# A layer kernel's side work re-planned around its matmuls, with x for the residual loaded in 32 by 32 blocks and turned by VectorE

## The chip, the cores and the metric

The kernel runs on one core of one Trainium2 chip. The metric is the device time of one execution in microseconds (us): the median of three runs, which for the kernel before is 998.66 us (996.66 to 998.80).

## What is computed

One layer of a sequence model, in float32, on 512 prompt tokens and 8 x 4 sample tokens (544 columns in all) of width 1024:

```
xn   = rmsnorm(x) ;  proj = xn @ w_in + b_in        # 4,000+ columns, then 3 x 1024 gates
o_gla  = chunked gated linear attention (4 heads)
o_m    = mLSTM: causal conv of mu -> silu -> q, k ; chunked recurrence with state C, n, m
o_r    = RG-LRU: causal conv of rx -> two block-diagonal gates -> linear scan, times gelu(ry)
mix  = sum over the 3 branches of sigmoid(gate) * (o_branch @ w_branch)
x    = x + mix @ w_out                              # the residual that needs x itself
u    = rmsnorm(x) @ w_up ; causal conv, gelu(u_a) * u_b
y    = rmsnorm_f(x + (...) @ w_down)                # written token by token
```

The new states of every recurrence and convolution are outputs too.

## The kernel before

**Layout and units.** Activations lie transposed: features on the 128 partitions, the 544 tokens along the free axis, as two halves of 272. Every weight matrix is cut into tiles of 128 output columns, and one such tile is a *unit*. Units are numbered: 0 the small gates, 1 to 8 q, k, v, 9 to 12 `mu`, 13 to 16 `rx`, 17 to 20 `ry`, 21 to 24 `gg`, 25 to 28 `mo`, 29 to 52 the 24 gate-and-branch units, 53 to 60 `w_out` (the first is `U_OUT`), 61 to 104 `w_up`, and 105 to 120 `w_down`, two units for each of eight output tiles. Precision comes from splitting: weights and activations are each held as a high part and a remainder, and `gemm` (line 588) makes three passes, so an ordinary unit is 8 x 3 x 2 = 48 matmuls of 128x272, and a gate-and-branch unit 48 and then 24.

**Engines.** SyncE (SP) loads weight tiles into two slots of `stage`; ScalarE copies a slot into `whi` (line 1083, 1092 or 1536) as soon as the unit two before is multiplied; GpSimd subtracts to give `wlo` (line 519; in the `w_up` stage VectorE does it); TensorE multiplies; ScalarE moves the result out (`evac`, `gate`). TensorE begins a unit only when its `wlo` is there and the result two units before has left PSUM.

**The plan.** The recurrences run beside the matmuls, in short steps. `plan(u, part, ...)` (lines 311 to 355) hangs steps on unit `u`: part 1 lies between the gate matmuls and the branch matmuls of a unit, part 0 after the unit. Every engine walks the same plan in the same order and does its own share of each step. So a step's place decides what is queued behind it on each engine. The steps that matter here:

- `rows` (line 1684): a chain of small VectorE operations on 4 partitions, begun by six memsets (1686 to 1691), for which TensorE's `rowt` at unit 9 waits.
- `rgc`, `rg`, `rgd` (1856, 791, 1281, 1864): the RG-LRU convolution, gates on TensorE (805) and ScalarE (1287 to 1296), and the scan on VectorE (1872 to 1890). The four groups stand at units 24, 26, 28 and 30. `rt[0]` and `rt[1]` hold the convolved rows in turn.
- `cs`, `csn` (783, 1816, 1260): the last inputs of both convolutions turned and stored; at unit 27. `rg(2)` on TensorE waits for their copies.
- `mconv`, `msilu`, `mqk` (1892, 1306, 816): the mLSTM convolution, its silu and q, k; at units 29 to 33.
- `rh` (809): turns the last states of the scan; it waits for the last `rgd` (`or` at 4) and stands in part 1 of unit 32.
- `mA`, `mB`, `mC`, `sH`, `sI`, `mout`, `mfin` (830 to 921): the mLSTM recurrence, one step for each half unit from unit 34 on. The sample heads are `sH` (turn the state) and `sI` (use it), with VectorE's update (1995 to 2005) between one `sI` and the next `sH`.

**x for the residual.** After branch `om` is ready, SP loads x as tokens by features in two transfers (lines 455, 456). Between units 53 and 54 TensorE turns it in 40 transposes (976 to 981) and VectorE copies them to `xt` (2073), two PSUM pairs in turn. Then come three memsets (2074 to 2076), of which the last raises `ssa`; SP waits for that before it loads `fraw` (463), the old states of the FFN convolution, in blocks of 128 bytes, and only then goes on with `w_out`. `residual` (2078) adds `w_out`'s result, and TensorE waits for its first step (`x1`) before the unit after the next.

**The end.** The eight `w_down` tiles give `yb`, turned back to tokens by `by_token` (1017), scaled by the gain (2182), squared (1516) and summed (2176). After the last tile come its transposes, the sum over features (1052), a square root (1544), a reciprocal, the scaling of five token tiles on VectorE and ScalarE (2215, 1549), and the stores.

Of the kernel before, what the change touches and what calls it, by code (L numbers as in the profile page):

```python
# [7 lines left out]
F32 = mybir.dt.float32  # L8
# [80 lines left out]
def layer(nc, io):  # L89
    ctx = ExitStack()  # L90
    with ctx:
# [222 lines left out]
        plan(1, 0, ("a2", 0))  # L314
        plan(3, 0, ("decays", 0))
# [30 lines left out]
        seq += [[("mA", NMC)]]  # L346
# [5 lines left out]
        seq += [[("m3", NMC), ("mout", 0), ("mfin", 0)]]  # L352
# [9 lines left out]
        def _(sp):  # L362
# [70 lines left out]

            for n in range(3):
                gates = tiles(w_in, C_GATE + GATE_OF[n] * D_MODEL, KD)
                rows_ = BRANCH_ROWS[n]
                outs = w_branch[rows_:rows_ + 512, :].rearrange("(k p) (m c) -> m p k c", p=P, c=P)
                u0 = U_GB + KD * n

                def pair_of_units(i):  # L440
                    for r in range(2):
                        slot = (u0 + r) % 2
                        free_stage(i * 2 + (u0 + r))
                        load(slot, one(gates, i * 2 + r), KT_IN)
                        sp.dma_start(stage[:, slot, KT_IN:KT_GB], one(outs, i * 2 + r)).then_inc(s(f"branch{slot}"), 16)

                done = 0
                if n == 2:
                    done = 2
                    for i in range(done):  # L450
                        pair_of_units(i)

                    sp.wait_ge(s("om"), 1)
                    sp.wait_ge(s("ch_out"), 64)
                    sp.dma_start(xp2[:], io["x_prompt"][0].rearrange("(t p) d -> p t d", p=P)).then_inc(s("late_in"), 16)
                    sp.dma_start(xs2[:], io["x_sample"].rearrange("b t d -> (b t) d")).then_inc(s("late_in"), 16)
                with sp.Fori(done, KD // 2) as i:
                    pair_of_units(i)
            load_all(U_OUT, tiles(w_out, 0, KD), 4, KT_IN)
# [43 lines left out]
        def _(pool):  # L503
# [77 lines left out]
        def _(pe):  # L581
# [29 lines left out]
            def start():  # L611
# [179 lines left out]
            def v_rg(i):  # L791

                pe.wait_ge(s("xc"), i + 1)
                if i == 0:
                    pe.wait_ge(s("bd_in"), 64)
                    pe.wait_ge(s("ss_new"), 2)
# [3 lines left out]
                if i == 2:  # L800
                    pe.wait_ge(s("state_rows"), 2)
                for w in range(2):
                    for r in range(2):
                        n = CONVM // 2
                        ins = mm(bank(4 + 2 * w + r)[:, 0:n], bd[:, w, i, :], rt[i % 2][:, r * n:(r + 1) * n],  # L805
# [120 lines left out]
            parts = {"a2": v_a2, "csn": nothing, "decays": nothing, "rgc": nothing, "mconv": nothing, "rgd": nothing, "rows": nothing, "rowst": nothing, "smp": nothing, "rowt": v_rows, "gprep": nothing, "gA": v_gA, "gB": v_gB, "gd": v_gd, "gfin": nothing,  # L926
# [90 lines left out]
            def by_token(r):  # L1017

                for t in range(5):
                    n = P if t < 4 else TS  # L1020
                    ins = tr(pair(2 + r)[0:n, t * P:(t + 1) * P], yb[:, r, t * P:t * P + n], P)
                ins.then_inc(s("y_tr"), 1)

# [11 lines left out]
            with pe.Fori(0, KD // 2 - 1) as i:  # L1035
                for r in range(2):

                    pe.wait_ge(s("x2"), i * 2 + (r + 1))
                    down(i * 2 + (r + 2), 0, r)
                    down(i * 2 + (r + 2), 1, r)  # L1040
                    pe.wait_ge(s("x2"), i * 2 + (r + 2))
                    pe.wait_ge(s("y_gain"), i * 2 + (r + 1))
                    by_token(1 - r)
            pe.wait_ge(s("x2"), KD)
            pe.wait_ge(s("y_gain"), KD - 1)
            by_token(1)

# [1196 lines left out]
```

## Time and profile before

| | |
|---|---|
| median of three runs | 998.66 us |
| the profiled execution, its own time | 999.17 us |
| its span, first to last instruction | 997.5 us |
| mean granted TensorE clock, share of full speed | 0.988 |
| TensorE busy | 970.6 us, 7540 matmuls |
| VectorE, ScalarE, GpSimd busy | 581.0, 410.6, 261.3 us |
| DMA, mean over the span | 90 GB/s |

The span and the execution's own time differ by 1.7 us, which lies around the instructions. Busy times are sums over an engine's instructions. PE stands for TensorE, DVE for VectorE, ACT for ScalarE, POOL for GpSimd, and a "q" behind a name for that engine's own queue. Starts are in us from the start of the span. A bracket `[2.32 <-DVE row L1721]` says how long the engine sat idle before the instruction and what ended that.

### The profile page before, as it was taken

How to read it: one execution, taken by the hardware profiler on the slowest of the kernel's cores; microseconds unless marked ns; L12 is line 12 of the kernel's file. 1: busy time of each engine (PE TensorE's matmuls, PEld its weight loads, DVE VectorE, ACT ScalarE, POOL GpSimd, SP SyncE). 2: the span in 40 equal slices, each digit the busy share in tenths (PEclk: the TensorE clock that was granted, in tenths of full speed). 3: DMA queues.
4: the chain of work that ended last, by engine and by line, in shares of the span. 5: the costliest groups of instructions: out<-in, count | busy, mean ns of one | idle time of the engine just before them, and what ended most of it. 6: DMA issues, size and time to landing. Idle time of an engine off the chain costs nothing.

```text
span 997.5 us, 19222 instructions
## 1 busy us (share of the span) xinstructions
PE 970.6 (97%) x7540; PEld 950.2 (95%) x7540; DVE 581.0 (58%) x904; ACT 410.6 (41%) x588; POOL 261.3 (26%) x147
## 2 busy tenths in 40 slices
PE   9999999998989999899999999999999999999995
PEld 8998999898979999898999999999999999999995
DVE  5585234359864456975545677776777777313132
ACT  6642333467654564223332344444444444212121
POOL 2543322234222221322432420110000010233330
PEclk9998999999999999998999999999999999999998
DMA  5335223244133122535223422332222233532222
GB/s 148 84 87 137 65 64 83 62 106 126 48 86 84 41 76 55 159 95 183 68 72 59 104 85 85 89 95 89 84 84 84 84 91 94 131 93 83 81 58 89
DMA packets 172016, 89.58 MB, mean 90 GB/s; under 512 B 13662, under 2 KB 169956, under 8 KB 171967
## 3 DMA queue, kind: packets, MB, share of 16 engines
q1 hardware_dynamic: 154341, 79.16, 28.6%
q10 hardware_dynamic: 17626, 9.74, 3.6%
q8 instruction: 35, 0.57, 0.2%
q14 instruction: 14, 0.11, 0.0%
HBM read 82.29 MB, written 6.32 MB: 89 GB/s over the span
## 4 chain that ended last, share of the span: by engine, by line
PE 84%; DVE 9%; ACT 3%; issue 2%; ACTq 0%; DMA 0%; POOL 0%; DVEq 0%; POOLq 0%
PE ps L597 73%; PE ps L586 2%; PE ps L615 1%; PE ps L826 1%; PE ps L656 1%; PE ps L908 1%; PE ps L805 1%; DVE rt L1881 1%; PE ps L622 0%; DVE bc L1650 0%; DVE gv L1849 0%; PE ps L846 0%; DVE orl L1890 0%; DVE mq L2010 0%; PE ps L752 0%
## 5 line engine op out<-in xcount | busy, mean ns | idle before, releaser
L519 POOL TENSOR_TENSOR wlo<-stage,whi 128x1024 fp32r<-128x1024 f32 (+2 forms) x77 | 229.0, 2974 | 479.3 <-ACT whi L1083 365.3
L597 PE MATMUL ps<-xh,whi 128*128 128x272 f32 x1536 | 324.0, 292 | 0.0
L597 PE MATMUL ps<-xh,wlo 128*128 128x272 f32 x1536 | 319.0, 289 | 0.0
L597 PE MATMUL ps<-xl,whi 128*128 128x272 f32 x1536 | 318.5, 289 | 0.0
L597 PEld LDWEIGHTS ps<-xh,whi 128*128 128x128 f32 x1536 | 243.8, 190 | 3.5 <-issue 1.3
L597 PEld LDWEIGHTS ps<-xl,whi 128*128 128x128 f32 x1536 | 243.2, 190 | 0.0
L597 PEld LDWEIGHTS ps<-xh,wlo 128*128 128x128 f32 x1536 | 241.5, 190 | 0.0
L1083 ACT ACTIVATE whi<-stage 128x1024 fp32r<-128x1024 f32 (+2 forms) x59 | 72.5, 1230 | 172.6 <-PE ps L597 146.3
L1092 ACT ACTIVATE whi<-stage 128x1024 fp32r<-128x1024 f32 (+1 forms) x54 | 59.9, 1109 | 142.8 <-PE ps L597 138.2
L570 POOL COPY up<-fst 128x16 f32 (+1 forms) x44 | 25.6, 584 | 229.2 <-DVE ca L2129 226.4
L2129 DVE SCALAR_TENSOR_TENSOR ca<-up,par,ca 128x560 f32<-128x560 f32 x88 | 70.3, 799 | 6.1 <-DVE ca L2129 3.2
L597 PE MATMUL ps<-hh,whi 128*128 128x272 f32 x352 | 73.6, 290 | 0.0
L597 PE MATMUL ps<-hl,whi 128*128 128x272 f32 x352 | 72.6, 287 | 0.0
L597 PE MATMUL ps<-hh,wlo 128*128 128x272 f32 x352 | 72.6, 287 | 0.0
L2119 DVE TENSOR_TENSOR wlo<-stage,whi 128x1024 fp32r<-128x1024 f32 (+1 forms) x44 | 54.7, 1243 | 10.0 <-ACT whi L1092 6.9
L2169 DVE TENSOR_TENSOR yb<-xt,ps 128x544 f32<-128x544 f32 x8 | 5.8, 721 | 88.2 <-PE ps L597 88.2
L597 PEld LDWEIGHTS ps<-hl,whi 128*128 128x128 f32 x352 | 55.5, 188 | 0.0
L597 PEld LDWEIGHTS ps<-hh,whi 128*128 128x128 f32 x352 | 54.9, 188 | 0.1
L597 PEld LDWEIGHTS ps<-hh,wlo 128*128 128x128 f32 x352 | 55.0, 188 | 0.0
L2109 DVE TENSOR_TENSOR up<-ps,rstd 128x272 f32<-128x272 f32 x44 | 19.4, 441 | 53.0 <-PE ps L597 53.0
L1482 ACT ACTIVATE ca<-up,par 128x560 f32<-128x560 f32 x44 | 37.7, 856 | 4.0 <-DVE up L2111 2.6
L1422 ACT ACTIVATE sg<-ps,par 128x544 f32<-128x544 f32 x24 | 17.2, 715 | 49.2 <-PE ps L597 44.0
(424 smaller groups left out, 1336.7 us busy)
## 6 DMA issues: line engine op xcount, KB each, us to landing
stage<-w_in SPq DMA_DIRECT2D x52, 512.0 KB, 3.9
stage<-w_up SPq DMA_DIRECT2D x44, 512.0 KB, 3.7
stage<-w_down SPq DMA_DIRECT2D x16, 704.0 KB, 4.5
stage<-w_branch SPq DMA_DIRECT2D x24, 256.0 KB, 4.2
stage<-w_out SPq DMA_DIRECT2D x8, 512.0 KB, 4.0
ch<-state_mlstm_C ACTq DMA_DIRECT2D x4, 512.0 KB, 4.1
s_mlstm_C<-ch ACTq DMA_DIRECT2D x4, 512.0 KB, 3.4
xp<-x_prompt SPq DMA_DIRECT2D x1, 2048.0 KB, 9.0
```

Of the source, the lines that this page charges most:

```text
L519: pool.tensor_tensor(wlo[:, slot, 0:kt], stage[:, slot, 0:kt], whi[:, slot, 0:kt].bitcast(F32), ALU.subtract).then_inc(s("lo"), 1)
L570: pool.tensor_copy(fsam(row[:, FPW:PADF])[:, :, 0:FW - 1], fs).then_inc(s("pads"), 1)
L586: return nc.tensor.transpose(out, in_, ident[0:k, 0:k])
L597: ins = mm(dst[:, r, :], w[:, slot, k0 + k, :], x(k)[:, r * HT:(r + 1) * HT], start=first and k == 0 and q == 0, stop=last and k == n - 1 ...
L615: mm(bank(b)[:, 256:384], ident[:], ident[:], start=True, stop=True)
L1083: func(whi[:, slot, 0:kt], stage[:, slot, 0:kt], ACT.Copy).then_inc(s("hi"), 1)
L1092: func(whi[:, slot, 0:kt], stage[:, slot, 0:kt], ACT.Copy).then_inc(s("hi"), 1)
L1422: func(split(sg[:]), halves(0), ACT.Sigmoid, bias=col).then_inc(s("gate_ev"), 1)
L1482: func(ca[:, r, 0:CONVF], up[:, r, 0:CONVF], ACT.Identity, scale=par[:, bass.ds(j + (P_FW + NF * r), 1)], bias=par[:, bass.ds(j + (P_FB + ...
L2109: v.tensor_tensor(row[:, FW - 1:FW - 1 + HT], src[:, 0, :], rstd[:, 0:HT], ALU.mult)
L2119: v.tensor_tensor(wlo[:, slot, 0:kt], stage[:, slot, 0:kt], whi[:, slot, 0:kt].bitcast(F32), ALU.subtract)\
L2129: v.scalar_tensor_tensor(out=out, in0=row[:, t:t + CONVF], scalar=par[:, bass.ds(j + (P_FW + 2 * NF * t + NF * r), 1)], in1=out, op0=ALU.m ...
```

## The change

In the order of the work:

1. Unit 0's high and low parts are made for the 68 columns in use. At the start, one scaling on ScalarE and two on VectorE move behind other work, and TensorE waits for them later.
2. The memsets of `rows` become a step of their own, `rowc`, at unit 2.
3. `rgc` for all four groups moves to units 15 to 18 and writes in place into `rx`; the copies of last inputs for `rx` go with it.
4. `mconv`, `msilu` and `cs` move to units 21 to 23, into four buffers, and `mcv` lies elsewhere. `rh` moves to part 1 of unit 31, `mprep` and `mqk` one unit earlier.
5. The mLSTM steps begin at unit 33 with one empty slot after `mA(NMC)` and one before the last.
6. x for the residual comes in 36 transfers of 32 by 32 blocks (128 bytes a row), among the last weight loads, and VectorE turns it with eight block transposes. TensorE's 40 transposes go.
7. The last `w_down` tile is made half by half, and the end of the work on each half begins on its own.

```diff
         plan(1, 0, ("a2", 0))
+        plan(2, 0, ("rowc", 0))
...
-        plan(16, 0, ("rgc", 0))
-        plan(17, 0, ("rgc", 1))
+        for i in range(4):
+            plan(U_RX + 2 + i, 0, ("rgc", i))
         plan(21, 0, ("gelu", 0))
-        plan(22, 0, ("csn", 0))
+        plan(21, 0, ("csn", 0), ("mconv", 0), ("mconv", 1))
+        plan(22, 0, ("cs", 0), ("cs", 1), ("mconv", 2), ("mconv", 3), ("msilu", 0), ("msilu", 1))
+        plan(23, 0, ("msilu", 2), ("msilu", 3))
...
-        plan(27, 0, ("cs", 0), ("cs", 1))
-        plan(29, 0, ("mconv", 0))
         plan(30, 1, ("rg", 3))
         plan(30, 0, ("rgd", 3))
-        plan(31, 0, ("msilu", 0), ("msilu", 1), ("mconv", 1), ("mconv", 2), ("mconv", 3))
-        plan(32, 1, ("rh", 0), ("msilu", 2), ("msilu", 3), ("mprep", 0))
-        plan(32, 0, ("mqk", 0))
-        plan(33, 1, ("mqk", 1), ("mqk", 2))
-        plan(33, 0, ("mqk", 3))
-        slots = [(u, p) for u in range(34, U_GB + 2 * KD) for p in (1, 0)]
+        plan(31, 1, ("rh", 0))
+        plan(31, 0, ("mprep", 0), ("mqk", 0))
+        plan(32, 1, ("mqk", 1), ("mqk", 2))
+        plan(32, 0, ("mqk", 3))
+        slots = [(u, p) for u in range(33, U_GB + 2 * KD) for p in (1, 0)]
...
-        seq += [[("mA", NMC)]]
+        seq += [[("mA", NMC)], []]
...
-        seq += [[("m3", NMC), ("mout", 0), ("mfin", 0)]]
+        seq += [[], [("m3", NMC), ("mout", 0), ("mfin", 0)]]
...
+            def tokens_in(k):
+
+                for a in range(4):
+                    part = io["x_prompt"][0].rearrange("(j t) (k a f) -> k a t j f", t=32, a=4, f=32)[k, a]
+                    dst = xq[32 * a:32 * a + 32, k, 0:SEQ].rearrange("p (j f) -> p j f", f=32)
+                    sp.dma_start(dst, part).then_inc(s("late_in"), 16)
+                if k < 4:
+                    part = io["x_sample"].rearrange("b t (k a f) -> a (b t) k f", a=4, f=32)[k]
+                    sp.dma_start(xq[32 * k:32 * k + 32, :, SEQ:T], part).then_inc(s("late_in"), 16)
...
+            sp.wait_ge(s("om"), 1)
+            for q in range(4):
+                unit_in(2 + q // 2, q % 2)
+                tokens_in(q)
+            for q in range(2):
+                free_stage(U_OUT + q)
+                load((U_OUT + q) % 2, one(tiles(w_out, 0, KD), q), KT_IN)
+                tokens_in(4 + 2 * q)
+                tokens_in(5 + 2 * q)
+            load_all(U_OUT + 2, tiles(w_out, 2 * P, KD - 2), 2, KT_IN)
...
                 if i == 0:
                     pe.wait_ge(s("bd_in"), 64)
-                    pe.wait_ge(s("ss_new"), 2)
+                    pe.wait_ge(s("state_rows"), 2)
                     pe.wait_ge(s("t3_copied"), NCH + 1)
                 else:
                     pe.wait_ge(s("rg_copied"), i)
-                if i == 2:
-                    pe.wait_ge(s("state_rows"), 2)
...
-            pe.wait_ge(s("late_in"), 32)
             pe.wait_ge(s("state_rows"), 5)
             pe.wait_ge(s("m3_copied"), NMC + 1)
-            for j in range(KD):
-                if j >= 2:
-                    pe.wait_ge(s("xt"), j - 1)
-                for t in range(4):
-                    tr(pair(2 + j % 2)[:, t * P:(t + 1) * P], xp2[:, t, j * P:(j + 1) * P], P)
-                tr(pair(2 + j % 2)[:, SEQ:T], xs2[:, j * P:(j + 1) * P], TS).then_inc(s("xt_tr"), 1)
...
+            m = KD - 1
+            pe.wait_ge(s("x2"), m - 1)
+            down(m, 0, 1)
+            pe.wait_ge(s("lo"), m * 2 + LO_UP0)
+            down_half(0, 0, KT_DOWN).then_inc(s("half_mm"), 1)
+            pe.wait_ge(s("x2"), m)
+            pe.wait_ge(s("y_gain"), m - 1)
+            by_token(0)
+            down_half(1, 0, 2)
+            pe.wait_ge(s("x2"), m + 1)
+            pe.wait_ge(s("y_gain"), m)
+            by_token(1, range(2))
+            down_half(1, 2, 3)
+            pe.wait_ge(s("yss"), m)
+            pe.wait_ge(s("ysq"), m + 1)
+            pe.wait_ge(s("y_gain"), m + 1)
+            token_sums(4, range(2))
+            down_half(1, 5, KT_DOWN - 5).then_inc(s("gemm"), 1)
+            pe.wait_ge(s("x2"), m + 2)
+            pe.wait_ge(s("y_gain"), m + 2)
+            by_token(1, range(2, 5))
+            pe.wait_ge(s("ysq"), m + 2)
+            token_sums(0, range(2, 5))
...
             dve.wait_ge(s("stored"), 4)
+            dve.wait_ge(s("late_in"), 576)
             for j in range(KD):
-                dve.wait_ge(s("xt_tr"), j + 1)
-                v.tensor_copy(xt[:, j, :], pair(2 + j % 2)[:, 0:T]).then_inc(s("xt"), 1)
+                v.transpose(xt[:, j, :], xq[:, j, :]).then_inc(s("xt"), 1)
+            dve.wait_ge(s("xt"), KD)
             v.memset(up[:, :, 0:FW - 1], 0.0)
             v.memset(fraw[:], 0.0)
             v.memset(ssa[:], 0.0).then_inc(s("ssa"), 1)
```

## Rows read from the trace of the kernel before

**Rows 1.** The page's head: the span.
```profile
span 997.5 us, 19222 instructions
```
**Rows 2.** Timeline of PE around three waits: start, duration, instruction, idle before it.
```profile
85.68 0.65 PE L586 MATMUL ps<-ident,big 100*128 100x100 f32 x5 [2.32 <-DVE row L1721]
...
240.01 3.73 PE L805 MATMUL ps<-rt,bd 128*128 128x284 f32 x8 [2.68 <-ACT rout L1263]
...
285.80 0.47 PE L826 MATMUL ps<-mcv,wq 128*128 128x272 f32 x1 [3.07 <-issue]
```
**Rows 3.** Who waited for whom, PE from 399 to 453: total, times, longest.
```profile
PE ps L586 <- DVE ch L2005: 2.7, 2, 2.0
PE ps L586 <- DVE ti L1949: 1.7, 1, 1.7
PE ps L908 <- issue: 0.9, 2, 0.7
PE ps L908 <- DVE kwb L1987: 0.4, 1, 0.4
```
**Rows 4.** The chain that ended last: start, duration, matmuls.
```profile
88.14 8.44 PE ps L597 x48
...
453.82 80.32 PE ps L597 x624
...
540.52 46.89 PE ps L597 x372
...
967.83 16.59 PE ps L597 x132
```
**Rows 5.** Windows: PE, PEld, DVE, ACT, POOL busy, PEclk, DMA share, GB/s.
```profile
282.00:286.00 4.00, 0.93 (x7) 0.74 (x7) 3.86 (x7) 3.22 (x5) 0.00 (x0) 1.00 0.05 11
454.00:456.00 2.00, 2.00 (x11) 2.00 (x10) 1.20 (x1) 1.50 (x4) 1.32 (x1) 0.50 0.50 152
```
**Rows 6.** Timeline of DVE from 67 to 80, the chain of `rows`.
```profile
67.98 0.51 DVE L1686 MEMSET big<- 128x544 f32 x1
...
79.23 2.51 DVE L1711 CAST rraw<-row 4x544 fp32r<-4x544 f32 x1
```
**Rows 7.** Timelines of ACT, DVE and PE around units 28 to 31.
```profile
242.06 0.70 ACT L1179 ACTIVATE mo<-ps,par 128x544 f32<-128x544 f32 x1
...
260.74 0.74 ACT L1287 ACTIVATE rt<-ps,par 128x568 f32<-128x568 f32 x1 [0.65 <-PE ps L805]
...
268.67 3.34 DVE L1881 COPY rt<-sml 128x8 f32<-128x8 f32 x1
...
274.86 3.90 DVE L1890 TENSOR_TENSOR orl<-rt,orh 128x544 fp32r<-128x544 f32 x1
...
269.55 0.41 PE L597 MATMUL ps<-ogh,whi 128*128 128x272 f32 x2
```
**Rows 8.** Timelines of DVE and ACT around `w_out`, 530 to 589.
```profile
530.65 2.00 DVE L2067 TENSOR_TENSOR ml<-mix,mh  x1 [0.83 <-ACT mh L1449]
...
544.81 0.73 DVE L2086 TENSOR_TENSOR ssa<-ssa,hp 128x544 f32<-128x544 f32 x1 [0.89 <-ACT hp L1460]
...
548.51 2.42 DVE L2086 TENSOR_TENSOR ssa<-ssa,hp 128x544 f32<-128x544 f32 x1 [0.92 <-ACT hp L1460]
...
587.69 1.63 DVE L2100 STREAM_TRANSPOSE fst<-fraw 128x1408 f32<-128x1408 f32 x1
...
553.60 1.06 ACT L1092 ACTIVATE whi<-stage 128x1024 fp32r<-128x1024 f32 x1 [4.55 <-DMA stage<-w_out]
```
**Rows 9.** SP's queue: the first `w_out` loads, and the transfers into `fraw`.
```profile
506.31 26.32 SPq L374 DMA_DIRECT2D stage<-w_out  x4
...
L463 SPq DMA_DIRECT2D fraw<-state_ffn_conv x4: 635/641/660, 543.4 to 545.4; - x4
...
DMA to landing us min/median/max: 3.9/4.7/5.2
```
**Rows 10.** ACT's queue: the last store.
```profile
991.50 0.36 ACTq L1071 DMA_DIRECT2D y_prompt<-ytok  x1
```

More of the change, by code:

```diff
@@ L163, in layer @@
         pm = at("pm", [P, 4, PADM], o)
-        xs2 = at("xs2", [TS, D_MODEL], o)
         o += RXB
         w0 = o
-        mcv = at("mcv", [P, H, T], o)
+        mcv = at("mcv", [P, H, T], rest + 4 * TB)
         mk = at("mk", [P, H, T], o + 4 * TB)
@@ L438, in _, with unit_in @@
                 u0 = U_GB + KD * n
-                def pair_of_units(i):
-                    for r in range(2):
[L442 to L459, printed above, removed]
+                def unit_in(i, r):
+                    slot = (u0 + r) % 2
+                    free_stage(i * 2 + (u0 + r))
+                    load(slot, one(gates, i * 2 + r), KT_IN)
+                    sp.dma_start(stage[:, slot, KT_IN:KT_GB], one(outs, i * 2 + r)).then_inc(s(f"branch{slot}"), 16)
+                with sp.Fori(0, KD // 2 if n < 2 else 2) as i:
+                    for r in range(2):
+                        unit_in(i, r)
+            sp.wait_ge(s("om"), 1)
[8 more added lines that the diff above has]
+            load_all(U_OUT + 2, tiles(w_out, 2 * P, KD - 2), 2, KT_IN)
             sp.wait_ge(s("ssa"), 1)
@@ L1015, in down, with by_token @@
                      first=half == 0, last=half == 1).then_inc(s("gemm"), 1)
-            def by_token(r):
-                for t in range(5):
+            def by_token(r, tiles=range(5)):
+                for t in tiles:
                     n = P if t < 4 else TS
@@ L1022, in by_token, with token_sums, down_half @@
                 ins.then_inc(s("y_tr"), 1)
+            def token_sums(b, tiles):
+                for t in tiles:
+                    n = P if t < 4 else TS
+                    mm(bank(b)[0:n, t:t + 1], yss[:, t * P:t * P + n], ones[:, 0:1], start=True, stop=False)
+                    ins = mm(bank(b)[0:n, t:t + 1], ysq[:, t * P:t * P + n], ones[:, 0:1], start=False, stop=True)
+                ins.then_inc(s("ss_mm"), 1)
+            def down_half(r, k0, n):
+                slot = (U_DOWN + 1) % 2
+                for k in range(k0, k0 + n):
+                    for q, (w, x) in enumerate(((whi, hh), (whi, hl), (wlo, hh))):
+                        ins = mm(halves(1)[:, r, :], w[:, slot, k, :], x[:, KT_DOWN + k, r * HT:(r + 1) * HT],
+                                 start=False, stop=k == KT_DOWN - 1 and q == 2)
+                return ins
             for m in range(2):
@@ L1562, in then, with conv @@
                 dve.wait_ge(s("dve_step"), done[0])
-            def conv(out, row, n, taps, w, b):
+            def conv(out, row, n, taps, w, b, last=lambda ins: ins):
                 then(v.tensor_scalar(out, row[:, 0:n], w(0), b, ALU.mult, ALU.add))
@@ L1571, in conv @@
                         then(ins)
-                return ins
+                return last(ins)
             v.memset(stage[:, 0, 0:KT_IN], 0.0).then_inc(s("cleared"), 1)
@@ L1605, in _ @@
                     v.tensor_copy(par[:, P_G1:P_G1 + KD], bank(7)[:, 128:128 + KD]).then_inc(s("gain"), 1)
+            for t in range(2, 4):
+                half = xtok[:, t, D_MODEL // 2:D_MODEL]
+                v.tensor_scalar(half, half, mstat[:, 5 + t:6 + t], None, ALU.mult).then_inc(s("scaled1"), 1)
             dve.wait_ge(s("gain"), 1)
@@ L2033, in nothing @@
                 pass
-            parts = {"a2": v_a2, "csn": v_csn, "decays": nothing, "rgc": v_rgc, "mconv": v_mconv, "rows": v_rows, "rowst": nothing, "smp": v_smp, "rowt": v_rowt, "gprep": v_gprep, "gA": v_gA, "gB": v_gB, "gd": v_gd, "gfin": v_gfin,
+            parts = {"a2": v_a2, "csn": v_csn, "decays": nothing, "rgc": v_rgc, "rowc": v_rowc, "mconv": v_mconv, "rows": v_rows, "rowst": nothing, "smp": v_smp, "rowt": v_rowt, "gprep": v_gprep, "gA": v_gA, "gB": v_gB, "gd": v_gd, "gfin": v_gfin,
                      "cs": nothing, "rg": nothing, "rgd": v_rg, "rh": nothing, "gelu": nothing, "mprep": v_mprep, "msilu": nothing, "mqk": v_mqk, "mA": v_mA, "mB": v_mB,
@@ L2219, in _shapes @@
+            v.reciprocal(fstat[0:TS, 4:5], fstat[0:TS, 4:5]).then_inc(s("y_rstd"), 1)
+            dve.wait_ge(s("y_rstd"), 2)
+            dve.wait_ge(s("y_gain"), KD + 2)
+            for t in (2, 4):
+                out_scaled(t)
 def _shapes():
```

175 lines of the change are left out of this document (100 added, 75 removed).

## The prediction

> **What bounds it now.** I read the page first, then the chain of waits, then TensorE's timeline. The span is 997.5 us [rows 1] against 999.17 us for the execution itself and a median of 998.66: the sum below is made against 999.17, and 0.5 us is taken off for the median. The chain is TensorE from end to end. In the steady stretches a matmul takes 16.59/132 = 0.126 us, so a unit of 48 takes 6.0 us [rows 4]. Only what removes TensorE's own work, its waits, or the slow clock after a wait can shorten this kernel.
>
> The reader should see four places where TensorE stops or does avoidable work. It waits 2.32 us for the `rows` chain, 2.68 us for the copies of `cs`, and 3.07 us before the first `mqk` [rows 2]. Between 399 and 453 it waits 2.7 + 1.7 + 0.9 + 0.4 = 5.7 us in six pieces [rows 3]. Between the chain's piece that ends at 453.82 + 80.32 = 534.1 and the one that begins at 540.5 it turns x: 6.4 us [rows 4]. And from the last gemm's end at 967.83 + 16.59 = 984.4 to the span's end are 13.1 us.
>
> **The clock** makes some waits dearer. After the wait before 85.68 the next unit takes 8.44 us where 6.0 is usual: 2.4 us lost [rows 4]. After the waits that end at 452 the granted clock is 0.50, the 1.2 GHz level, in 454 to 456; but within 282 to 286, where the 3.07 us wait lies, it stays 1.00 [rows 5]. So a wait of some 2 to 3 us may or may not cost 2.4 more.
>
> **The change, part by part.** Times are on the axis of the kernel before.
>
> *Start.* 68 instead of 128 columns shorten two passes; ScalarE's moved scaling takes their place ahead of the second `xh`. No wait of TensorE between its first instruction and 85.68 is listed, since warm-up matmuls fill it. Zero; between 0.5 less and 0.7 more.
>
> *`rowc`.* The chain sheds its memsets, 2.9 us from 67.98 [rows 6], which at unit 2 lie beside GpSimd's pass. But the cast at 79.23 took 2.51 us for 544 elements, where an add of the same length takes 0.73 [rows 6, 8]: VectorE waited for GpSimd, whose passes are timed by ScalarE and the gemms, not by this chain. Starting earlier, the chain meets an earlier pass, and I expect the same cast behind the same pass. I take 0.3 us of gain. The bounds are 0 and 4.7, the whole wait with its slow clock.
>
> *`cs`, `rgc`, `mconv`, `msilu` moved.* The convolutions fill VectorE's idle time ahead of `gfin`; if they ran over, `rg(0)` on ScalarE would wait (it now waits for `mcv`). TensorE still makes the 8 transposes of `cs`, now after unit 22, so everything behind shifts by 1.0 us and gets it back at unit 27. The wait for `rout` (2.68, and 8 matmuls in 3.73 us) goes. What is late next is ScalarE: unit 29 needs all of `evac`, which ended at 242.06 + 0.70 = 242.8 [rows 7]. That chain, ScalarE's gates and VectorE's scan in turn, loses the `cs` copies (about 2.5 us) and starts 1.0 later. So TensorE begins unit 29 about 1.5 us earlier, then waits for gate 0, whose ScalarE work also sits behind `rg(2)`. At unit 30 I take nothing gained, 1.5 either way.
>
> *`rh` one unit earlier.* Here a wait is added. In the kernel before, from ScalarE's first gate of `rg(3)` at 260.74 to the end of `orl` at 274.86 + 3.90 = 278.8 are 18.0 us, and `rh` in unit 32 met it with nothing to spare. Now `rh` stands where unit 31 goes from gate to branch, which TensorE reached at 269.55 [rows 7], 9 us earlier. Since TensorE stops there, the next weight pass on GpSimd is not released, and `orl` needs some 0.7 us instead of 3.90: ready at 275.6. TensorE waits 6.0 us. Behind it are queued the branch of unit 31, `mqk`, and with `gemm` 31 ScalarE's next `whi`. In return the 3.07 us wait goes, since the copy it waited for is already done. After 6 us of standing still I count one clock drop, 2.4 us. Together 5.3 us lost. The bounds: 3.0 of waiting without a drop, if VectorE's copy at 268.67 (3.34 us for 8 elements, behind GpSimd [rows 7]) slips ahead, so nothing lost; or two drops and the chain 1.5 late, 9 lost.
>
> *mLSTM slots.* `sH` now follows `sI` after a gate (6 us) and precedes it by a branch (3 us). The 2.7 us waits for `ch` lay where `sH` came 3 us after `sI`. The last step gets an extra 9 us after `sI(3)`, which covers `head_out` and the last `ch`. All 5.7 us go, and with the last two waits the drop at 454, 2.4 us. Gain 8.1. Between 4, if `sI` 3 us after `sH` waits for ScalarE's `cts` copy, and 9.5.
>
> *x for the residual.* TensorE sheds 6.4 us. VectorE is free at 530.65 + 2.00 = 532.65 and turns eight tiles: 1.63 us for 1408 columns gives 0.65 for 544, so 5.3 us, to 537.9. The three memsets take 2.0, to 539.9, and `residual` 0.7 after the gemm that now ends at 540.1. The next unit starts at 540.9: 0.8 us of wait. GpSimd makes a weight pass in this time. An add with both inputs in SBUF takes 2.42 instead of 0.73 us when it meets one [rows 8]. No row shows a transpose meeting one: it costs 0, as the memsets do, or 2.4. I take 0, for a transpose reads one tensor, at one element per cycle. The Trainium skill (SBUF — State Buffer, Who interferes with whom) says that a VectorE instruction with one SBUF input outside the two-port modes does not contend with GpSimd. By it the sum keeps its 0; without it the other end would add 2.4.
>
> Then SP. Before, the load of `w_out`'s fifth tile stood behind the wait for `ssa` and the four `fraw` transfers, and ScalarE waited 4.55 us for it, until 553.60 [rows 8], with some 2 us to spare before TensorE. `ssa` now comes 3.3 us earlier and TensorE 5.6 earlier: 0.9 us of wait. Net 6.4 - 0.8 - 0.9 = 4.7 gained, between 2.3 and 5.6.
>
> The blocks themselves: 36 transfers, 32 of 512 blocks and 4 of 256, each block 128 bytes. SP spends 0.64 us on each [rows 9], 3 us behind each weight load, every 9 us: hidden. The nearest price is `fraw`: 2816 such blocks, issued from 543.4 to 545.4, all landed 5.2 us after the last at most, 7.2 us: 2.6 ns a block. The 8192 blocks behind `w_out`'s first load at 506.3 then take 21 us, and the second tile's weights some 3: 531, against 532.65. Hidden, narrowly, by this pessimistic price.
>
> *End.* The last tile's first half is finished, turned, summed and scaled beside the second half's matmuls. Inserted transposes and sums move the last gemm to 984.4 + 1.3 = 985.7. After it remain half an add (0.45), three transposes, a gain, sums, root and reciprocal (2.2 together), and one scaling (1.15): last issue at 989.6 instead of 991.50 [rows 10]. Before, 6.0 us followed, with 2.1 MB in flight; now half of it is out already, so 4.7. End at 994.3: 3.2 gained, between 1.5 and 4.5.
>
> **Sum:** -0.3 + 0 + 5.3 - 8.1 - 4.7 - 3.2 = -11.0. 999.17 - 11.0 - 0.5 = 987.7.
>
> **Rivals.**
> (a) *GpSimd stays out of the way*, at `rh` or at `rowc`: 3 to 5 us less, so 979 to 984. For it: the margins at both places are tenths of a us. Against: each chain has met the pass before.
> (b) *Gain given back beside the main path*: `sI` waits for `cts`, or the transposes wait for GpSimd: 4 + 2.4 more, 990 to 994. For it: the steps in a branch slot have 3 us where they had 6.
> (c) *Slower*: the blocks arrive late. TensorE then waits for `x1`, since VectorE's transposes begin only when all 36 have landed. The blocks behind 506.3 take 21 us by `fraw`'s price, ready at 531; to lose the 11 us of the sum they must be ready at 532.65 + 11 = 544, so a block must cost over 1.6 times that price, and 20 us more of wait if it costs 2.5 times. Result 1000 to 1010. The Trainium skill (DMA: Bandwidth & Descriptors, Specifications) says that transfers under 512 bytes make the engine read, modify and write. That speaks against this change; the rows of `fraw` already contain such a cost.
> (d) *It does not do what it says*: TensorE's freed 6.4 us all become waiting, and `rh` eats the rest: 997 to 1000.
>
> **Chances.** Forecast case 0.55 (983 to 991), (a) 0.19, (b) 0.16, (c) 0.06, (d) 0.04. The range 980 to 994 takes in the first with its bounds, most of (a), and (b). A measurement here can tell about 0.2%, 2 us. Faster by more: 0.89; within: 0.04; slower: 0.07.
>
> **What would show it.** In the new profile: TensorE idle about 6 us between gate and branch of unit 31, ended by `orl`; the waits before 85.68 still near 2 us; none at `ch` or `ti` and a clock of 1.00 after them; no `xp` transposes, eight transposes of 0.65 us, then a wait under 1.5 us; the last store under 4.5 us after the last gemm. The forecast is wrong if TensorE's wait at `rh` is under 3 us or over 9, if `w_out` units wait for weights by more than 2 us, or if a new wait at `sI` exceeds 1 us.

## The result, and the profile after

The changed kernel takes 993.25 us in the median of 4 runs against 998.14 for the kernel before: a ratio of 0.9956, 95% interval 0.994 to 0.9972. A second series on another chip, 12 runs against 29, gave 995.24 against 997.29: ratio 0.998 (0.9964 to 0.9996). So the change gains 2 to 5 us; the prediction said 11. The direction was right, the size was not. The first median does lie in the stated 980 to 994, but only at the end that had been added for rival (b); the second lies above it. The profiled execution took 995.84 us with a span of 994.1, against 999.17 and 997.5 [rows 1].

The first view to read is who waited for whom: TensorE from 225 to 465 us of the changed kernel (total us, times, longest).

```profile
PE ps L598 <- DVE orl L1946: 5.9, 1, 5.9
PE ps L609 <- ACT sg L1464: 5.2, 2, 4.3
PE ps L918 <- ACT cts L1418: 2.3, 1, 2.3
PE ps L609 <- ACT mo L1219: 1.8, 1, 1.8
PE ps L598 <- DVE ch L2058: 1.5, 1, 1.5
PE ps L852 <- DVE ct L2023: 0.6, 1, 0.6
```

The sum is some 17 us. The same stretch of the kernel before had 12.1 us: 2.68 and 3.07 [rows 2], 5.7 [rows 3], and 0.61 for `ct` at 388. The waits for `rout`, before `mqk` and for `ti` went as intended, and of the two for `ch` one is left. New are `mo` (1.76), `sg` (4.30, and 0.85 later on), `orl` (5.86) and `cts` (2.31).

To place gains and losses, take an event that every unit has and compare its start in both kernels. ScalarE's copy into `whi` for a unit starts when TensorE is through with the unit two before. Here it is for units 24, 50 and 59 of the changed kernel:

```profile
194.11 1.06 ACT L1122 ACTIVATE whi<-stage 128x1024 fp32r<-128x1024 f32 x1 [1.69 <-PE ps L609]
...
496.55 1.50 ACT L1131 ACTIVATE whi<-stage 128x1536 fp32r<-128x1536 f32 x1 [2.19 <-PE ps L609]
...
563.86 1.06 ACT L1131 ACTIVATE whi<-stage 128x1024 fp32r<-128x1024 f32 x1 [3.06 <-PE ps L609]
```

The same three copies started at 196.47, 492.02 and 564.88 in the kernel before. So the changed kernel is 2.4 us ahead at unit 24, 4.5 us behind at unit 50, and 1.0 us ahead at unit 59; at the end it is 3.4 us ahead. Everything before unit 24 gains 2.4, the stretch of the re-planned recurrences loses 6.9, x for the residual gains 5.5, the end 2.4.

Now the four places in detail. First `rows`, TensorE's timeline:

```profile
84.83 0.65 PE L598 MATMUL ps<-ident,big 100*128 100x100 f32 x5 [1.41 <-DVE row L1774]
```

The wait fell from 2.32 [rows 2] to 1.41. Second, units 28 to 30: GpSimd, VectorE, ScalarE, TensorE:

```profile
234.59 6.92 POOL L531 TENSOR_TENSOR wlo<-stage,whi 128x1536 fp32r<-128x1536 f32 x2 [8.51 <-ACT whi L1122]
238.14 4.57 DVE L1938 TENSOR_TENSOR_SCAN rt<-rt,rt 128x568 f32<-128x568 f32 x1
...
237.81 0.70 ACT L1219 ACTIVATE mo<-ps,par 128x544 f32<-128x544 f32 x1
243.77 0.73 ACT L1329 ACTIVATE rt<-ps,par 128x568 f32<-128x568 f32 x1 [5.25 <-DVE rt L1942]
...
251.32 0.71 ACT L1464 ACTIVATE sg<-ps,par 128x544 f32<-128x544 f32 x1
...
252.18 0.79 PE L609 MATMUL ps<-xh,whi 128*128 128x272 f32 x2 [4.30 <-ACT sg L1464]
```

ScalarE stands 5.25 us in front of the third group until VectorE's second scan is through, and only after that group's gates and three table loads does the sigmoid of unit 29 follow. TensorE, which reached this group 2.6 us earlier than before, has by then done both halves of unit 29 and waits 4.30 us before unit 30.

The scan is late for a reason that lies on GpSimd. In the kernel before it was:

```profile
239.73 1.34 DVE L1882 TENSOR_TENSOR_SCAN rt<-rt,rt 128x568 f32<-128x568 f32 x1
```

There GpSimd's two passes stood apart, at 236.18 and 242.23, and the scan fell between them. Without the `cs` copies ScalarE made the second `whi` 4.2 us earlier (236.44 instead of 240.67), the two passes ran back to back, and the scan took 3.2 us more beside the second. So ScalarE began the third group's gates at 243.77, where the kernel before began them at 243.78: all of the head start was gone.

Third, `rh`, VectorE and TensorE:

```profile
270.93 3.28 DVE L1937 COPY rt<-sml 128x8 f32<-128x8 f32 x1
...
277.06 0.72 DVE L1946 TENSOR_TENSOR orl<-rt,orh 128x544 fp32r<-128x544 f32 x1
...
277.83 1.02 PE L598 MATMUL ps<-ident,rhn 128*9 128x128 f32 x4 [5.86 <-DVE orl L1946]
```

Fourth, unit 42, where the sample steps begin: VectorE, GpSimd, ScalarE and TensorE.

```profile
398.36 3.98 DVE L2063 SCALAR_TENSOR_TENSOR mq<-mq,par,mo 128x512 f32<-128x512 f32 x1
402.84 3.86 DVE L2074 TENSOR_TENSOR oml<-mq,omh 128x512 fp32r<-128x512 f32 x1
...
397.16 4.63 POOL L531 TENSOR_TENSOR wlo<-stage,whi 128x1536 fp32r<-128x1536 f32 x1 [13.45 <-ACT whi L1122]
402.44 3.71 POOL L531 TENSOR_TENSOR wlo<-stage,whi 128x1536 fp32r<-128x1536 f32 x1 [0.64 <-ACT whi L1122]
...
416.33 0.38 ACTq L1413 DMA_DIRECT2D ch<-state_mlstm_C  x1
416.80 1.02 ACT L1418 ACTIVATE cts<-ps 128x1024 f32<-128x1024 f32 x1 [4.24 <-DMA s_mlstm_C<-ch]
...
411.47 1.06 PE L598 MATMUL ps<-ident,ch 128*128 128x128 f32 x8 [1.50 <-DVE ch L2058]
...
417.88 2.54 PE L918 MATMUL ps<-cts,qbm 128*32 128x129 f32 x13 [2.31 <-ACT cts L1418]
```

Two of VectorE's products lie beside two GpSimd passes and take 3.98 and 3.86 us; the same two a step later take 0.73 and 0.69 in the kernel before. The state's update stands behind them and is late. Then ScalarE, in `sH(1)`, first waits for the store of a state buffer so as to reload it, and only then copies `cts`, for which TensorE waits. The clock after these waits, from the windows (columns as in [rows 5], the granted clock third from the right):

```profile
254.00:256.00 2.00, 2.00 (x11) 2.00 (x11) 2.00 (x2) 0.00 (x0) 2.00 (x1) 0.50 0.00 0
...
278.00:280.00 2.00, 2.00 (x10) 1.83 (x9) 0.00 (x0) 0.59 (x1) 0.00 (x0) 0.50 0.16 43
...
420.00:422.00 2.00, 2.00 (x10) 1.13 (x8) 0.00 (x0) 0.00 (x0) 2.00 (x1) 0.54 0.00 0
```

Each is at the lower level, 1.2 GHz, for all or most of its 2 us. The first two hold 11 and 10 matmuls where the usual 0.126 us each [rows 4] gives 16; the third has smaller ones. Measured between starts that both kernels have, 2.7 us are lost behind the sigmoid wait: from the first matmul of unit 30 to the gates of the fourth group are 8.70 us instead of 6.00. Behind `rh` the branch of unit 31 takes 4.6 us for its 24 matmuls instead of 3.0, so 1.6 are lost. Behind `cts` I estimate 1.7, from the length of the slow stretch.

Last, x and the end: VectorE, ScalarE's queue, SP's queue.

```profile
537.11 5.12 DVE L2126 STREAM_TRANSPOSE xt<-xq 128x544 f32<-128x544 f32 x8
...
545.12 0.51 PE L609 MATMUL ps<-mh,whi 128*128 128x272 f32 x2 [0.41 <-DVE xt L2137]
...
989.17 0.36 ACTq L1109 DMA_DIRECT2D y_prompt<-ytok  x1
989.42 0.34 SPq L509 DMA_DIRECT2D y_sample<-ytok  x1
```

### The profile page after: what moved, and what is told of

Read it like the earlier page. It is cut to its first block, busy times and chain, and to the rows that moved or that the text cites. A ratio compares the mean times of both kernels' runs of the same rounds, so it can differ in the third digit from the quotient of the medians.

```text
span 994.1 us, 19164 instructions
## 1 busy us (share of the span) xinstructions
PE 965.5 (97%) x7510; PEld 945.9 (95%) x7510; DVE 577.7 (58%) x906; ACT 402.5 (40%) x584; POOL 261.8 (26%) x147
## 4 chain that ended last, share of the span: by engine, by line
issue 44%; PE 44%; POOL 9%; ACT 1%; DMA 1%; POOLq 0%; DVE 0%; DVEq 0%
PE ps L609 42%; POOL wlo L531 9%; PE ps L1040 1%; PE ps L598 1%; DMA xtok<-x_prompt 1%; PE ps L668 0%; ACT junk L1144 0%; PE ps L634 0%; POOLq L564 0%; PE ps L627 0%; ACT xtok L1160 0%; PE ps L1031 0%; PE ps L1032 0%; ACT whi L1122 0%; PE ps L1000 0%
## 5 line engine op out<-in xcount | busy, mean ns | idle before, releaser
L531 POOL TENSOR_TENSOR wlo<-stage,whi 128x1024 fp32r<-128x1024 f32 (+3 forms) x77 | 229.5, 2981 | 477.7 <-ACT whi L1122 371.6
L1122 ACT ACTIVATE whi<-stage 128x1024 fp32r<-128x1024 f32 (+3 forms) x59 | 72.1, 1222 | 146.0 <-PE ps L609 131.3
L609 PE MATMUL ps<-hh,whi 128*128 128x272 f32 x330 | 69.0, 291 | 0.0
L609 PE MATMUL ps<-hl,whi 128*128 128x272 f32 x330 | 68.1, 287 | 0.0
L609 PE MATMUL ps<-hh,wlo 128*128 128x272 f32 x330 | 68.0, 287 | 0.0
L609 PEld LDWEIGHTS ps<-hl,whi 128*128 128x128 f32 x330 | 52.0, 188 | 0.0
L609 PEld LDWEIGHTS ps<-hh,whi 128*128 128x128 f32 x330 | 51.5, 188 | 0.1
L609 PEld LDWEIGHTS ps<-hh,wlo 128*128 128x128 f32 x330 | 51.5, 188 | 0.0
```

Of the source, the lines that this page charges most:

```text
L531: pool.tensor_tensor(wlo[:, slot, 0:kt, 0:n], stage[:, slot, 0:kt, 0:n], whi[:, slot, 0:kt, 0:n].bitcast(F32), ALU.subtract).then_inc(s("l ...
L609: ins = mm(dst[:, r, :], w[:, slot, k0 + k, :], x(k)[:, r * HT:(r + 1) * HT], start=first and k == 0 and q == 0, stop=last and k == n - 1 ...
L1122: func(whi[:, slot, 0:kt, 0:n], stage[:, slot, 0:kt, 0:n], ACT.Copy).then_inc(s("hi"), 1)
```

## The experiments

All ratios are to the kernel before, whose medians were 997.29 us in the first series (four kernels), 997.53 in the second and 997.44 in the third.

**The changed kernel again**, unedited, as the control.

> The changed kernel once more, beside the kernel before on one chip. The theory: the profile of the changed kernel (span 994.1 us against 997.5) is a fair sample, and the gain is 3 to 5 us, ratio 0.995 to 0.997. The rival: that profile fell on an unlucky meeting of VectorE and GpSimd, and the usual gain is 6 to 8 us, ratio 0.992 to 0.994. The places of TensorE's waits (1.8 before unit 29, 4.3 in unit 29, 5.9 at rh, 1.5 and 2.3 at unit 42) tell which.

995.24 us (990.49 to 997.91, 12 runs), ratio 0.998 (0.9964 to 0.9996). In this profile the same waits stand at the same places (1.78, 4.29, 5.88, 1.99, 1.97), so the first profile was a fair sample of the waits and the rival falls. The gain itself, 2 us in this series, is under the 3 to 5 that the theory gave. Its span is 991.7, 2.4 us shorter. One difference is the clock behind the `rows` wait, which is again 1.41 us long. From 88 to 90 us, the profile shown above and then this one:

```profile
88.00:90.00 2.00, 2.00 (x11) 2.00 (x10) 2.00 (x4) 1.53 (x6) 1.98 (x1) 0.50 0.00 0
```

```profile
88.00:90.00 2.00, 2.00 (x18) 2.00 (x17) 2.00 (x4) 1.50 (x6) 2.00 (x1) 1.00 0.00 0
```

**The reload behind the copy of `cts`** (ScalarE, `sH`).

```diff
-                if h == 1:
-                    act.wait_ge(s("ch_out"), 16)
-                    act.dma_start(ch_buf[0][:], ...)
                 act.wait_ge(s("ch_tr"), h + 1)
...
                 func(cts[:, :, 0:P], ...).then_inc(s("cts"), 1)
+                if h == 1:
+                    act.wait_ge(s("ch_out"), 16)
+                    act.dma_start(ch_buf[0][:], ...)
```

> ScalarE's reload of the first state buffer, and its wait for the store of that buffer, stand behind the copy of cts instead of ahead of it. Theory (the wait for the store stands in front of the copy): TensorE's wait of 2.31 us before the second sample step and the slow stretch after it (about 1.7 us) go, so 3 to 4 us less than the changed kernel; the 1.5 us wait for ch stays. Rival (the copy is late since VectorE's update was late, held up by GpSimd): the wait stays over 1.5 us and the time moves by less than 1 us.

992.0 us, ratio 0.9941 (0.9928 to 0.9954): 3.2 us under the control. The wait for `cts` is gone and no window from 404 to 426 is below full clock; the wait for `ch` is there (1.72). The theory holds.

**The third group of gates inside unit 29.**

```diff
-        for i in range(3):
+        for i in range(2):
             plan(24 + 2 * i, 0, ("rg", i), ("rgd", i))
+        plan(29, 1, ("rg", 2), ("rgd", 2))
```

> The third group's gates and scan stand between the gate and the branch matmuls of unit 29 instead of after unit 28. Theory (TensorE's 4.3 us wait in unit 29, and the slow clock after it, come from the gate's sigmoid standing behind that group on ScalarE): wait and slow stretch, 4.3 + 2.9, go, and what stands behind waits for the same chain a little later: 3 to 7 us less than the changed kernel. Rival (VectorE's scan chain, held up by GpSimd, is the bound whatever stands in front of the sigmoid): the wait comes back at the rh step, which grows from 5.9 to over 9 us, and the time moves by less than 1.5 us.

998.6 us, ratio 1.0016 (1.0006 to 1.0025): 3.4 us over the control. The sigmoid wait went, but TensorE waits 3.69 us before unit 29 and, a unit later,

```profile
264.31 0.82 PE L610 MATMUL ps<-ogh,whi 128*128 128x272 f32 x2 [4.55 <-DVE mix L2105]
```

since now VectorE's `mix` of unit 29 stands behind the scan. `rh` waits 5.98. The theory falls, and so does the rival as it stood: the wait at `rh` did not grow, and the time moved by more than 1.5 us. `rh` starts at 281.08, 3.3 us later than in the changed kernel, of which 0.5 is there before the second scan already. So moving the group shifted the chain's end back instead of leaving it.

**`rh` after the branch of unit 31.**

```diff
-        plan(31, 1, ("rh", 0))
-        plan(31, 0, ("mprep", 0), ("mqk", 0))
+        plan(31, 0, ("rh", 0), ("mprep", 0), ("mqk", 0))
```

> rh stands after the branch of unit 31 instead of before it, 3 us of TensorE's work later. Theory (as the prediction had it: while TensorE stands, the next weight pass on GpSimd isn't released; if it goes on, that pass is released and orl meets it): orl takes 3.5 to 3.9 us instead of 0.72, TensorE still waits 5 to 6 us, the time moves by less than 1.5 us. Rival (the chain has its own time): orl is ready at the same 277.8, TensorE waits 2.5 to 3 us, and the time falls by 3 us or more.

997.03 us, ratio 1.0003 (0.9993 to 1.0013), 1.8 over the control. TensorE's wait is 6.00 us. VectorE and GpSimd show why:

```profile
273.28 3.82 DVE L1945 TENSOR_TENSOR orl<-rt,orh 128x544 fp32r<-128x544 f32 x1
...
272.83 3.69 POOL L530 TENSOR_TENSOR wlo<-stage,whi 128x1536 fp32r<-128x1536 f32 x1 [2.43 <-ACT whi L1121]
```

TensorE's further work released the pass, and `orl` met it: 3.82 us for what takes 0.72 in the changed kernel. The theory holds in the waits: 3 us of work put in front of a wait bought none of it back. The time moved by 0.3 us more than its bound, which is small beside the 7.4 us over which the control's runs lie.

**The old plan of the recurrences, with everything else of the change.** The places, the buffers and the waits of `rgc`, `cs`, `mconv`, `msilu`, `rh`, `mqk` and the mLSTM steps are those of before.

```diff
-        for i in range(4):
-            plan(U_RX + 2 + i, 0, ("rgc", i))
+        plan(16, 0, ("rgc", 0))
+        plan(17, 0, ("rgc", 1))
...
+        plan(27, 0, ("cs", 0), ("cs", 1))
...
+        plan(32, 1, ("rh", 0), ("msilu", 2), ("msilu", 3), ("mprep", 0))
...
-        seq += [[], [("m3", NMC), ("mout", 0), ("mfin", 0)]]
+        seq += [[("m3", NMC), ("mout", 0), ("mfin", 0)]]
```

> The changed kernel with the whole plan of the recurrences undone: rgc, cs, mconv, msilu, rh, mqk and the mLSTM steps stand and write where they did before; rowc, the blocks of x and the new end stay. Theory (the re-planned recurrences lose: by the two profiles 6.9 us between unit 25 and unit 47, the other parts gain 10.3 us): 986 to 989 us, ratio 0.988 to 0.991, and the waits for rout, before mqk, for ch and ti are back, 12 us in all. Rival (those 6.9 us are chance of the clock and of GpSimd): within 2 us of the changed kernel, 992 to 996.

987.04 us (986.22 to 987.54), ratio 0.9896 (0.9877 to 0.9916). The theory holds in time and in the waits: 2.66 for `rout`, 3.07 before `mqk`, 2.02, 1.67 and 0.70 for `ch` and `ti`. The second scan takes 1.34 us again. `rowc`, the blocks and the end gain 10.5 us by the medians; the re-planned recurrences give back 6 to 8 of it.

**x turned by TensorE again.** Loads, 40 transposes and copies as before, the rest as changed.

```diff
-                v.transpose(xt[:, j, :], xq[:, j, :]).then_inc(s("xt"), 1)
+                dve.wait_ge(s("xt_tr"), j + 1)
+                v.tensor_copy(xt[:, j, :], pair(2 + j % 2)[:, 0:T]).then_inc(s("xt"), 1)
```

> The changed kernel with x for the residual loaded in two transfers and turned by TensorE again. Theory (the profiles show 5.55 us gained there): 5 to 6 us more than the changed kernel, 998 to 1001 us, ratio 1.001 to 1.004, and 40 transposes in 6.4 us. Rival (the small blocks cost elsewhere, in weight loads or the DMA queues, what they save here): 0 to 3 us more.

1000.92 us, ratio 1.0033 (1.0019 to 1.0048): 5.7 us over the control by the medians, 5.3 by the ratios, as they stand in two series. The theory holds; the 36 transfers of small blocks cost nothing that the time shows.

**The gate groups one unit earlier.**

```diff
-            plan(24 + 2 * i, 0, ("rg", i), ("rgd", i))
+            plan(23 + 2 * i, 0, ("rg", i), ("rgd", i))
...
-        plan(30, 1, ("rg", 3))
-        plan(30, 0, ("rgd", 3))
+        plan(29, 1, ("rg", 3))
+        plan(29, 0, ("rgd", 3))
```

> All four rg and rgd steps of the changed kernel stand one unit earlier (23, 25, 27, and 29 with its gate). Theory (the chain of ScalarE's gates and VectorE's scans is the bound from unit 28 to 31, and its inputs are ready since unit 23): it starts some 6 us earlier, so the waits before unit 29 and in it (1.8 + 4.3) and at rh (5.9) shrink by 6 us or more in sum, and the time falls by 5 to 9 us against the changed kernel. Rival (VectorE is the bound there, with gfin behind rgd(0), 8 us of work, so the chain keeps its end): the rh wait stays at 5 to 6 us and the time moves by less than 2 us.

1000.31 us, ratio 1.0028 (1.0009 to 1.0047). `rh`'s wait is gone, and two longer ones stand ahead of it (TensorE, then ScalarE before the first):

```profile
232.20 0.82 PE L609 MATMUL ps<-xh,whi 128*128 128x272 f32 x2 [7.86 <-ACT mo L1219]
...
257.32 0.82 PE L609 MATMUL ps<-xh,whi 128*128 128x272 f32 x2 [8.79 <-ACT mo L1219]
...
230.13 1.28 ACT L1219 ACT_TABLE_LOAD   x1 [11.78 <-DVE ogl L1909]
```

Both theories fall on the time. What ScalarE waited for the first time was VectorE's `gfin` (its last operation is L1909), now behind the first scan. The second time it waited 4.42 us for the second scan and then made that group's gates; the copies `mo` that free PSUM stood behind both. The rival was right about VectorE, wrong about `rh`. The second scan itself took 1.34 us here, so it is not its length that made these two waits.

**That, and the reload, and `rh` waiting for `rg_o`.**

```diff
             def v_rh(_):
-                pe.wait_ge(s("or"), 4)
+                pe.wait_ge(s("rg_o"), 4)
```

> The run before this one, and ScalarE's reload behind the copy of cts, and rh waiting for the scan's last output (rg_o) instead of orl. Theory: the gains add: rh's wait 1.3 us shorter, the cts wait gone, so 3 to 5 us less than with rg one unit early alone, about 983 to 987 us, ratio near 0.986. Rival (what TensorE gains at rh it waits for at the branch of unit 37 or the first mqk, and the clock's fall moves elsewhere): within 1.5 us of that run.

997.72 us, ratio 1.0 (0.9986 to 1.0013), 2.6 under the run before it. The `cts` wait went; `rh` had no wait left to shorten, so this did not try `rg_o`. The 983 to 987 rested on the run before and fell with it.

**Early convolutions with the old places of the rest.**

```diff
-        plan(31, 1, ("rh", 0))
-        plan(31, 0, ("mprep", 0), ("mqk", 0))
...
+        plan(32, 1, ("rh", 0), ("mprep", 0))
+        plan(32, 0, ("mqk", 0))
...
-        slots = [(u, p) for u in range(33, U_GB + 2 * KD) for p in (1, 0)]
+        slots = [(u, p) for u in range(34, U_GB + 2 * KD) for p in (1, 0)]
```

> The changed kernel with rh, mprep, mqk and the mLSTM steps where they stood before; rgc, cs, mconv and msilu stay early, and so do the other parts. It differs from the run with the whole old plan by the early convolutions alone. Theory (the moved cs copies save no time, since TensorE then waits for the gate's sigmoid in unit 29, 1.8 + 4.3 us and a slow stretch): waits at units 28 and 29 as in the changed kernel, none before mqk, 987 to 991 us, that is 0 to 4 us over the 987.0 with the old plan. Rival (the early convolutions were a gain, and rh and the new slots alone lose): 982 to 985 us.

987.9 us, ratio 0.9895 (0.9879 to 0.9912): 7.3 us under the control, 0.9 over the old plan. Waits of 1.76 and 4.29 us before units 29 and 30, none at `rh`, none before `mqk`. The theory holds, and this shows that the wait before `mqk` goes by the early convolutions, with `rh` where it was.

**The old plan with `cs` alone at unit 23.**

```diff
-        plan(27, 0, ("cs", 0), ("cs", 1))
+        plan(23, 0, ("cs", 0), ("cs", 1))
```

> The old plan with cs alone moved, from unit 27 to unit 23. Theory (the same chain of ScalarE's gates and VectorE's scans is next): the wait of 2.66 us for rout goes, and TensorE waits 1 to 2 us before unit 29 and 3.5 to 4.5 us in it for the sigmoid; the time stays within 2 us of 987.0 or rises to 990. Rival: no new wait over 1 us, 983 to 985 us.

993.59 us, ratio 0.9955 (0.994 to 0.997): 6.6 us over the old plan. The waits are as the theory said, 1.64 and 4.31, and the second scan takes 4.57 us beside two passes back to back,

```profile
251.87 0.79 PE L610 MATMUL ps<-xh,whi 128*128 128x272 f32 x2 [4.31 <-ACT sg L1465]
...
254.00:256.00 2.00, 2.00 (x11) 2.00 (x10) 2.00 (x1) 0.00 (x0) 2.00 (x1) 0.50 0.00 0
```

but the time is 3.6 us over its bound. By the copies into `whi`, 4.8 of the 6.6 us are there by unit 32, and 1.7 more come behind the wait before `mqk`, where the clock fell this time (0.50 from 290 to 292) and not in the old plan's profile. Taking a 2.66 us wait away cost more than it. In the profiles of all eight kernels with `cs` early and the second group at unit 26 that scan takes 4.55 to 4.58 us; in the four with `cs` at unit 27, and in the two with the second group at unit 25, it takes 1.34.

**The old plan with `msilu(1)` behind `rh`.**

```diff
-        plan(31, 0, ("msilu", 0), ("msilu", 1), ("mconv", 1), ("mconv", 2), ("mconv", 3))
-        plan(32, 1, ("rh", 0), ("msilu", 2), ("msilu", 3), ("mprep", 0))
+        plan(31, 0, ("msilu", 0), ("mconv", 1), ("mconv", 2), ("mconv", 3))
+        plan(32, 1, ("rh", 0), ("msilu", 1), ("msilu", 2), ("msilu", 3), ("mprep", 0))
```

> The old plan with msilu(1) behind rh instead of in unit 31. Theory (the 3.07 us before the first mqk are ScalarE's: its msilu(1) waits for VectorE's convolution, and the sigmoid of the gate and the copy of rh's rows stand behind that): the wait falls to under 1 us and the time by 2 to 3.5 us, 983.5 to 985 us. Rival (VectorE's convolutions are late anyway and the next mqk waits for them): a wait of 2 us or more at a later mqk, 986.5 to 988 us.

983.5 us (983.29 to 983.59), ratio 0.9857 (0.9839 to 0.9874). The 3.07 us are gone; 0.71 and 0.47 stand at the next two `mqk`. The theory holds, and this kernel beats both the kernel before, by 14 us, and the changed one, by 10 to 12.

**And each `mfp` behind `sI`**, with the reload behind the copy.

```diff
-            seq += [[("sH", h)], [("sI", h)]]
-        for h in range(H):
-            seq[3 * NMC + 1 + h].append(("mfp", h))
+            seq += [[("sH", h)], [("sI", h), ("mfp", h)]]
```

> The run before this one, and each mfp step behind sI instead of ahead of it, and the reload behind the copy of cts. Theory (VectorE's product of mfp(0) meets GpSimd's pass, 3.93 us, and stands in front of the update that the next transposes of ch wait for): the 2.0 us wait for ch shrinks to under 0.5 us and with it its slow stretch, 2 to 4 us less than that run. Rival (VectorE's update meets the same pass itself): the wait stays over 1.5 us, within 1 us of that run.

983.63 us (981.92 to 985.23, 4 runs), ratio 0.9864 (0.9843 to 0.9884): no gain in the median. The wait for `ch` shrank as the theory said:

```profile
401.37 1.06 PE L597 MATMUL ps<-ident,ch 128*128 128x128 f32 x8 [0.20 <-DVE ch L2057]
```

The rival's meeting came as well: the first product of VectorE's update took 4.45 us beside the pass instead of 1.22, but without `mfp` in front of it the wait went all the same. A wait of 0.87 us for `oml` came at 452.7, since now the last `mfp` steps are late; and the four runs spread over 3.3 us where the four of the run with `msilu(1)` behind `rh` spread over 0.3. The wait was explained, its worth not. The run makes two edits at once, so neither is priced by it.

What wasn't run: both repairs of unit 42 in the changed kernel's own slots, and early convolutions with `cs` at unit 27. So how much of the missing gain of the new slots the two repairs would bring together stays open. Nor was a kernel run that keeps GpSimd's second pass off the second scan with all else left, so what that meeting alone costs is an estimate: 3.2 us of the 4.30 us wait.

## Why the prediction was off by 7.6 us, step by step

The sum was -11.0 against the profiled execution; its span moved by -3.4. The terms, by the profiles:

- *Start*: predicted 0, measured 0.1 behind at unit 2, too little to count; it is left out of the sum below.
- *`rowc`*: -0.3 predicted, -2.4 measured, inside the bounds. The chain did meet GpSimd again, as argued, in other places, and the wait shrank by 0.9. The other 1.5 us are a shorter slow stretch behind it. The control, the same kernel, has none there, so the length of that stretch varies from execution to execution and can't be put down to the change.
- *`cs` and the convolutions moved*: 0 predicted, +4.6 measured. **This is the first step that failed.** It named the right successor, TensorE waiting for gate 0 behind `rg(2)`, and took the exchange of one wait for another as even. Two things were missing. It let ScalarE's gates start earlier by the 2.5 us of the `cs` copies, less 1.0; they started at the same time as before, since the scan that they wait for took 4.57 us instead of 1.34 beside a pass that ScalarE's earlier `whi` had released. And it had no slow clock behind the new wait. TensorE began unit 29 4.8 us earlier than in the kernel before, not 1.5, but unit 30 at 252.18 instead of 252.62: of its lead of 2.36 us 1.9 were lost, and the slow clock cost 2.7 more. The run with `cs` alone moved shows it without the rest of the change: 4.8 us by unit 32, and the same scan of 4.57 us.
- *`rh`*: +5.3 predicted, +4.0 measured. From the gates of the fourth group to the first step of the mLSTM, the changed kernel loses 4.0 us once one unit, 9.0 us, is allowed for: the waits make 5.86 - 3.07 = 2.8, the slow clock 1.6, and 0.4 go the other way. The wait was forecast as 6.0 and its end by `orl` at some 0.7 us; the run with `rh` behind the branch confirms the mechanism, that a standing TensorE holds GpSimd's pass back. But the 3.07 us that the step set against it did not belong to it: they go through the early convolutions, as the run with `rh` in its old place shows. That run gains 3.3 us over the same stretch, so moving `rh` alone was a loss of about 7.3.
- *mLSTM slots*: -8.1 predicted, -1.7 measured, from the first mLSTM step to unit 50. **This is the second step that failed**, and the largest. The waits for `ti` and the last `ch` did go (0.86 us for a sigmoid is there instead). But the prediction spaced `sH` and `sI` by TensorE's time and left out what stands in front of them on VectorE and ScalarE: `mfp(0)` meeting GpSimd (`ch`, 1.5 us) and ScalarE's reload waiting for a store (`cts`, 2.31 us and 1.7 of slow clock). The second had the 6 us of gate work to hide in where `sH` stood ahead of the gate; the new parity left it the 3 us of a branch. The 2.4 us of slow clock at 454 that the step counted as won are not in every kernel with these waits either: behind the same 1.67 and 0.70 us the clock fell in four profiles and stayed at 1.00 in two (the old plan, and the last run). The prediction's own rival (b) had the wait of `sI` for `cts`, with the time 990 to 994 that came in the first series, at 0.16. The reload's part is shown (3.2 us); that of `mfp` is shown in the old slots only, and there for the wait and not for the time.
- *x for the residual*: -4.7 predicted, -5.55 measured. Eight transposes took 5.12 us (0.64 each; 0.65 forecast). VectorE began them where `ml` ended, so the blocks had landed; rival (c) has nothing left. TensorE waited 0.41 instead of 0.8, and under 0.2 for the fifth tile. GpSimd's pass from 539.85 to 542.26 lay beside the last transposes and did not lengthen them. The Trainium skill (SBUF — State Buffer, Who interferes with whom) has this for instructions with one SBUF input outside the two-port modes; by that rule, the trace agrees.
- *End*: -3.2 predicted, -2.4 measured. The last gemm ended 1.7 us later than without the insertions instead of 1.3, and the last issue came 4.4 us behind it instead of 3.9; the 4.7 us to the span's end are as forecast.

Sum of the measured terms: -2.4 + 4.6 + 4.0 - 1.7 - 5.55 - 2.4 = -3.45, the -3.4 of the span but for rounding. Against the forecast, the two failed steps are 11.0 us too hopeful; the others, 3.45 net too careful. Of these, 1.5 are the clock at `rowc`, which was luck.

## What to carry to other kernels

When a wait is removed, follow the engine that now runs ahead to the next thing that it needs, and price the wait that it finds there with the same terms as the one removed, clock included. For a step placed anew, list on every engine what is queued in front of it, waits for buffers to be stored among them: the spacing on the busiest engine hides or bares these. An engine that stands still also holds back what it would have released, and one that runs earlier releases it earlier: here a pass moved by 4 us onto a scan. So the wait's end is not the one that the old trace shows.

## What the runs showed that I had not expected

- The clock is partly chance. Behind the same 1.41 us wait at 84.8 us, it went to the lower level in 9 of 13 profiles of kernels with `rowc` (the changed one and the 12 runs) and stayed up in 4. Behind the 3.07 us wait before `mqk` it stayed up in two profiles (the kernel before, the old plan) and fell in one (the old plan with `cs` at unit 23). Behind every wait of 4.2 us and more in the middle of these 13 profiles, 17 of them, it fell.
- Of two kernels with almost the same waits, that with `mfp` behind `sI` spread over 3.3 us and the other over 0.3, and the control over 7.4. A gain of 2 us in the median of 4 runs of such a kernel is not safe.
- 2.66 us of waiting for `rout` were worth more than nothing: with the `cs` copies in its way, ScalarE released GpSimd's second pass late enough for the scan to fit between two passes, and TensorE did not stand 4.3 us before unit 30.
